# Units of 1024, 1024, 1024 and 512 columns in place of seven of 512 in the expert layer of a hybrid decoder trunk

**Trace summary.** The page is one execution under the profiler, slowest core; times in us unless marked ns, Lnnn a source line. Parts: engine busy times, 40 slices in busy tenths (PEclk is TensorE's granted clock), DMA queues, the critical chain, the costliest instruction groups (busy, mean ns, idle before and its releaser), DMA issues.

```text
span 1533.0 us, 19573 instructions
## 1 busy us (share of the span) xinstructions
PE 1408.2 (92%) x7079; PEld 1189.4 (78%) x7079; DVE 1167.9 (76%) x990; ACT 956.5 (62%) x843; POOL 168.3 (11%) x239
## 2 busy tenths in 40 slices
PE   7399898999999699999999999999999999999993
PEld 6278788998878588878878878878878877887882
DVE  5287476545466588888888888888888888889883
ACT  5134533444534477777787777777777777777771
POOL 4421499000211010000000000000000000000000
PEclk9698999999998899999999999999999999999997
DMA  8843344555442599999989989989999998998982
GB/s 306 354 123 98 122 153 144 185 192 188 150 131 69 192 365 393 370 342 394 394 321 396 393 323 394 394 321 396 394 337 380 396 383 331 394 388 333 393 329 98
DMA packets 201518, 450.62 MB, mean 294 GB/s; under 512 B 10144, under 2 KB 33152, under 8 KB 201312
## 3 DMA queue, kind: packets, MB, share of 16 engines
q1 hardware_dynamic: 198624, 442.82, 78.3%
q0 software_dynamic: 2848, 7.21, 2.0%
HBM read 427.85 MB, written 20.97 MB: 293 GB/s over the span
## 4 chain that ended last, share of the span: by engine, by line
issue 65%; PE 24%; DVE 4%; DMA 2%; SPq 2%; ACT 1%; POOL 1%; POOLq 0%; DVEq 0%
PE psum L1442 7%; PE psum L1443 7%; PE psum L1444 7%; DVE llo L989 2%; DMA ringA<-in_w_in 1%; SPq L375 1%; SPq L374 1%; PE psum L1431 1%; PE psum L1549 1%; DMA par<-in_params 1%; PE psum L1548 1%; PE psum L1506 1%; ACT lhi L767 0%; ACT xs L746 0%; POOL scratch_xg L715 0%
## 5 line engine op out<-in xcount | busy, mean ns | idle before, releaser
L1274 DVE TENSOR_TENSOR wlo<-ringM,whi 128x2048 fp32r<-128x2048 f32 x240 | 547.2, 2292 | 87.8 <-ACT whi L914 87.7
L914 ACT ACTIVATE whi<-ringM 128x2048 fp32r<-128x2048 f32 x240 | 458.4, 1916 | 93.8 <-PE psum L1444 93.7
L1442 PE MATMUL psum<-whi,xgh 128*128 128x512 f32 x896 | 354.5, 396 | 6.3 <-DVE wlo L1274 6.3
L1444 PE MATMUL psum<-whi,xgl 128*128 128x512 f32 x896 | 349.4, 390 | 0.0
L1443 PE MATMUL psum<-wlo,xgh 128*128 128x512 f32 x896 | 348.8, 389 | 0.0
L989 DVE TENSOR_TENSOR llo<-ringA,lhi 128x1024 fp32r<-128x1024 f32 x122 | 167.6, 1416 | 155.7 <-ACT lhi L767 155.4
L767 ACT ACTIVATE lhi<-ringA 128x1024 fp32r<-128x1024 f32 x122 | 122.5, 1053 | 195.2 <-PE psum L1444 154.5
L1274 DVE TENSOR_TENSOR wlo<-ringA,whi 128x2048 fp32r<-128x2048 f32 x96 | 218.9, 2292 | 21.4 <-ACT whi L914 20.7
L1442 PEld LDWEIGHTS psum<-whi,xgh 128*128 128x128 f32 x896 | 168.3, 188 | 43.3 <-DVE wlo L1274 9.2
L1444 PEld LDWEIGHTS psum<-whi,xgl 128*128 128x128 f32 x896 | 168.1, 188 | 36.0
L914 ACT ACTIVATE whi<-ringA 128x2048 fp32r<-128x2048 f32 x96 | 184.3, 1920 | 18.2 <-PE psum L1444 18.0
(11 more groups left out here) (300 smaller groups left out, 1708.7 us busy)
## 6 DMA issues: line engine op xcount, KB each, us to landing
ringM<-in_moe_w_up SPq DMA_DIRECT2D x96, 1024.0 KB, 7.7
ringM<-in_moe_w_down SPq DMA_DIRECT2D x80, 1024.0 KB, 6.9
ringM<-in_moe_w_gate SPq DMA_DIRECT2D x64, 1024.0 KB, 7.5
ringA<-in_moe_w_gate SPq DMA_DIRECT2D x48, 1024.0 KB, 6.7
ringA<-in_moe_w_down SPq DMA_DIRECT2D x32, 1024.0 KB, 7.5
ringA<-in_w_in SPq DMA_DIRECT2D x20, 1024.0 KB, 5.6
ringA<-in_moe_w_up SPq DMA_DIRECT2D x16, 1024.0 KB, 6.2
ringA<-in_ffn_w_gate SPq DMA_DIRECT2D x11, 1024.0 KB, 5.2
```

What stands on the lines that cost most here:

```text
L914: s.activation(whi[:, mt % RS, :], ringM[mt % RM], ACT.Copy).then_inc(whi_ready, 1)
L1274: v.tensor_tensor(wlo[:, mt % RS, :], ringM[mt % RM], whi[:, mt % RS, :].bitcast(F32), ALU.subtract).then_inc(wlo_ready, 1)
L1442: m(o, ah, bh, start=start, stop=False, skip_group_check=True)
L1444: return m(o, al, bh, start=False, stop=stop, skip_group_check=True)
```

**Starting point.**

- time, median of 3 runs: 1533.73 us
- profiled execution, its own time: 1534.89 us
- its span in the profile: 1533.0 us
- granted TensorE clock, mean: 0.965
- TensorE busy: 1408.2 us (92%)
- VectorE busy: 1167.9 us (76%)
- ScalarE busy: 956.5 us (62%)
- moved by DMA: 450.62 MB, mean 294 GB/s

**Reference program.**

```python
def swiglu(x, w_gate, w_up, w_down):
    return (jax.nn.silu(x @ w_gate) * (x @ w_up)) @ w_down

def moe_swiglu(x, router, w_gate, w_up, w_down):
    b, s, d = x.shape
    t = x.reshape(b * s, d)
    probs = jax.nn.softmax((t @ router).astype(jnp.float32), axis=-1)
    top_p, top_i = lax.top_k(probs, TOP_K)
    top_p = top_p / jnp.sum(top_p, axis=-1, keepdims=True)
    gates = jnp.sum(jax.nn.one_hot(top_i, N_EXPERTS, dtype=jnp.float32) * top_p[..., None], axis=1)
    out = jnp.zeros((b * s, d), jnp.float32)
    for e in range(N_EXPERTS):
        out = out + gates[:, e:e + 1] * swiglu(t, w_gate[e], w_up[e], w_down[e]).astype(jnp.float32)
    return out.astype(x.dtype).reshape(b, s, d)
```

**Patch.** The inner width is cut in units of 1024, 1024, 1024 and 512 columns. A gate or up tile of a wide unit has 256 rows and 1024 columns in place of 512 rows and 512 columns; there are 42 tiles of 1 MB per expert as before. There is one turn per unit, of 8 blocks (4 in the last). The turn of a unit stands behind the first gate tile of the next one; that of the last unit between two down tiles of the one before. silu, product and the split of the hidden block work on 1024 columns at once, in single buffers `msil` and `mh`. The output `yb` of an expert is written by one copy of ScalarE, where there was one of ScalarE and one of VectorE. The gather goes to PSUM banks 2 and 3.

```diff
-    mgu_at = lambda u: 4 if u == 0 else 6 * u + 2
-    md_at = lambda u: 6 * u + (10 if u < MU - 1 else 6)
+    NU = (MU + 1) // 2
+    UB = [min(2, MU - 2 * u) for u in range(NU)]
+    MTILES = []
+    for u in range(NU):
+        MTILES += [(kind, u, r) for kind in "gu" for r in range(2 * UB[u])]
+        if u:
+            MTILES += [("d", u - 1, r) for r in range(2 * UB[u - 1])]
+    MTILES += [("d", NU - 1, r) for r in range(2 * UB[NU - 1])]
+    assert len(MTILES) == ET
+    first_tile = lambda kind, u: MTILES.index((kind, u, 0))
+    after_tiles = lambda kind, u: first_tile(kind, u) + 2 * UB[u]
+    LAST_D = first_tile("d", NU - 1)
...
-        msil = [take(f"msil{i}", BLK, at=PG_at + BLK * i) for i in range(2)]
-        mh = take("mh", 2, BLK, at=PG_at + 2 * BLK)
+        msil = take("msil", 2 * BLK, at=PG_at)
+        mh = take("mh", 2 * BLK, at=PG_at + 2 * BLK)
+        parts = lambda u: slice(0, 8) if u < NU - 1 else slice(8, 8 + 4 * UB[u])
...
+                kind, u, r = MTILES[m]
                 if kind == "d":
-                    r0 = (4 * u + 2 * half) * P
+                    r0 = (8 * u + 2 * r) * P
                     return 2, m_down[0].rearrange("e r n -> e r n")[e, r0:r0 + 2 * P, :].rearrange(
                         "(c p) n -> p c n", p=P)
                 w = m_gate if kind == "g" else m_up
-                return 4, w[0][e, half * 4 * P:(half + 1) * 4 * P, u * BLK:(u + 1) * BLK].rearrange(
+                nk = KC // (2 * UB[u])
+                return nk, w[0][e, r * nk * P:(r + 1) * nk * P, 2 * u * BLK:(2 * u + UB[u]) * BLK].rearrange(
...
-                    sp.wait_ge(yD_ready, e + (ps * NE + 2))
                     sp.dma_start(rows_of(scr_yg)[e, ps], yb).then_inc(y_stored, 16)
 
                 with sp.Fori(0, NE - 1) as e:
@@ -465,8 +468,8 @@
                             sp.dma_start(xg, rows_of(scr_xg)[e + 1, ps]).then_inc(xg_in, 16)
                         n = m + RM
 
-                        if n != 8:
-                            sp.wait_ge(wlo_ready, e * ET + (used0 + m + 1 + (n == 7)))
+                        if n != first_tile("d", 0):
+                            sp.wait_ge(wlo_ready, e * ET + (used0 + m + 1 + (n + 1 == first_tile("d", 0))))
...
                 def silu(e, u):
 
-                    act.wait_ge(mtile_used, e * ET + (k0 + mgu_at(u)))
-                    if u >= 2:
-
-                        act.wait_ge(mh_ready, e * MU + (n0 + u - 1))
-                    s.activation(msil[u % 2], PB[u % 2], ACT.Silu).then_inc(msil_ready, 1)
+                    act.wait_ge(mtile_used, e * ET + (k0 + after_tiles("g", u)))
+                    if u:
+
+                        act.wait_ge(mh_ready, e * NU + (n0 + u))
+                    n = UB[u]
+                    s.activation(msil[:, 0:n * BLK], psum[:, 0:n, :].rearrange("p a b -> p (a b)"),
+                                 ACT.Silu).then_inc(msil_ready, 1)
 
                 def turned(e, u):
-                    act.wait_ge(mhT_ps, e * MU + (n0 + u + 1))
-                    s.activation(mhh[:, u % 2, :, :].rearrange("p a b -> p (a b)"), PB[6],
-                                 ACT.Copy).then_inc(mhh_ready, 1)
+                    act.wait_ge(mhT_ps, e * NU + (n0 + u + 1))
+                    s.activation(mhh[:, parts(u), :].rearrange("p a b -> p (a b)"),
+                                 psum[:, 6:6 + UB[u], :].rearrange("p a b -> p (a b)"), ACT.Copy).then_inc(mhh_ready, 1)
 
                 def expert(e, final):
 
                     for c in range(ET):
                         if c + RS - 1 < ET or not final:
                             high(e, c + RS - 1, ps)
-                        for u in range(MU):
-                            if mgu_at(u) == c + 1:
+                        for u in range(NU):
+                            if after_tiles("g", u) == c:
                                 silu(e, u)
-                            if u and mgu_at(u) - 2 == c + 1:
+                            if u and first_tile("g", u) + 1 == c:
                                 turned(e, u - 1)
-                        if c + 1 == ET - 2:
-                            turned(e, MU - 1)
-                            if not final:
-                                gathered(e + 1)
-                    act.wait_ge(mh_ready, e * MU + (n0 + MU))
+                        if c == LAST_D - 2:
+                            turned(e, NU - 1)
+                        if c == LAST_D - 1 and not final:
+                            gathered(e + 1)
                     act.wait_ge(mtile_used, e * ET + (k0 + ET))
                     act.wait_ge(y_stored, e * 16 + 16 * (G0 + 1))
-                    s.activation(yb[:, 0:BLK], PB[4], ACT.Copy).then_inc(yA_ready, 1)
+                    s.activation(yb, psum[:, 4:6, :].rearrange("p a b -> p (a b)"), ACT.Copy).then_inc(yA_ready, 1)
...
                 def product(e, u):
-                    dve.wait_ge(msil_ready, e * MU + (n0 + u + 1))
-                    if u >= 2:
-
-                        dve.wait_ge(mhT_ps, e * MU + (n0 + u - 1))
-                    v.tensor_tensor(mh[:, u % 2, :], msil[u % 2], PB[2 + u % 2], ALU.mult).then_inc(mh_ready, 1)
+                    dve.wait_ge(msil_ready, e * NU + (n0 + u + 1))
+                    dve.wait_ge(mtile_used, e * ET + (k0 + after_tiles("u", u)))
+                    if u:
+
+                        dve.wait_ge(mhT_ps, e * NU + (n0 + u))
+                    n = UB[u]
+                    v.tensor_tensor(mh[:, 0:n * BLK], msil[:, 0:n * BLK], psum[:, 2:2 + n, :].rearrange("p a b -> p (a b)"),
+                                    ALU.mult).then_inc(mh_ready, 1)
 
                 def turned(e, u):
-                    dve.wait_ge(mhh_ready, e * MU + (n0 + u + 1))
-                    v.tensor_tensor(mhl[:, u % 2, :, :].rearrange("p a b -> p (a b)"), PB[6],
-                                    mhh[:, u % 2, :, :].rearrange("p a b -> p (a b)").bitcast(F32),
+                    dve.wait_ge(mhh_ready, e * NU + (n0 + u + 1))
+                    v.tensor_tensor(mhl[:, parts(u), :].rearrange("p a b -> p (a b)"),
+                                    psum[:, 6:6 + UB[u], :].rearrange("p a b -> p (a b)"),
+                                    mhh[:, parts(u), :].rearrange("p a b -> p (a b)").bitcast(F32),
                                     ALU.subtract).then_inc(mhl_ready, 1)
 
                 def expert(e, final):
                     for c in range(ET):
                         if c + RS - 1 < ET or not final:
                             low(e, c + RS - 1, ps)
-                        for u in range(MU):
-                            if mgu_at(u) == c + 1:
+                        for u in range(NU):
+                            if after_tiles("u", u) == c:
                                 product(e, u)
-                            if u and mgu_at(u) - 2 == c + 1:
+                            if u and first_tile("g", u) + 1 == c:
                                 turned(e, u - 1)
-                        if c + 1 == ET - 2:
-                            turned(e, MU - 1)
-                            if not final:
-                                gathered(e + 1)
-                    dve.wait_ge(mtile_used, e * ET + (k0 + ET))
-                    dve.wait_ge(y_stored, e * 16 + 16 * (G0 + 1))
-                    v.tensor_copy(yb[:, BLK:D], PB[5]).then_inc(yD_ready, 1)
...
+                    def gate_or_up(u, which, tiles):
+                        t0, n, nk = first_tile("gu"[which], u), UB[u], KC // (2 * UB[u])
+                        for r in tiles:
+                            wh, wl = (w.rearrange("p (c n) -> p c n", c=nk) for w in came(t0 + r))
+                            for c in range(nk):
+                                kc = nk * r + c
                                 if u == 0 and which == 0:
                                     pe.wait_ge(xgl_ready, e * KC + (KC * G0 + kc + 1))
-                                last = three(PB[2 * which + u % 2], xgh[:, kc, :], xgl[:, kc, :],
-                                             wh[:, c, :], wl[:, c, :], kc == 0, kc == KC - 1)
+                                for b in range(n):
+                                    cols = slice(b * BLK, (b + 1) * BLK)
+                                    last = three(PB[2 * which + b], xgh[:, kc, :], xgl[:, kc, :],
+                                                 wh[:, c, cols], wl[:, c, cols], kc == 0, kc == KC - 1)
                             last.then_inc(mtile_used, 1)
 
                     def turn(u):
-                        pe.wait_ge(mh_ready, e * MU + (n0 + u + 1))
-                        for k in range(4):
-                            last = tr(PB[6][:, 128 * k:128 * k + 128], mh[:, u % 2, 128 * k:128 * k + 128], ident)
+                        pe.wait_ge(mh_ready, e * NU + (n0 + u + 1))
+                        for k in range(4 * UB[u]):
+                            last = tr(PB[6 + k // 4][:, 128 * (k % 4):128 * (k % 4) + 128],
```

(115 more changed lines are left out.)

**Predicted.** TensorE was taken to bound the expert stage; -1.8 + 3.0 + 0.4 = +1.6 us per expert, times 8 +12.8 us, plus 0.4 us at the end, taken as +12 us: 1545.5 us, range 1537 to 1552.

**After the run.** New time over old: 1.014, so slower.

| | before | changed |
|---|---|---|
| time, median of 4 runs | 1533.47 us | 1555.15 us |
| ratio, 95% interval | | 1.014 [1.0126, 1.0153] |
| span of the profiled execution | 1533.0 us | 1552.1 us |
| TensorE, VectorE busy | 92%, 76% | 91%, 74% |
| distance of the gathers of two experts in a row | 121.4 us, each time | 123.65 or 125.25 us, in turn |

The change costs 21.7 us, nearly twice the 12 us that were forecast. The last row is read from the gather of each expert on TensorE, 652.9 to 1381.2 us before and 651.3 to 1398.1 us after. The period of an expert grows by 3.1 us on average, and it alternates. The changed kernel reaches the first gather 1.5 us earlier and takes 2.3 us longer from the last one to its end, so of the 19.1 us by which the span grew, 18.3 us come in the six periods between.

A forecast was written before the change was run, and what follows sets the result against it.

The forecast's parts named there:

- +1.6 us per expert: Expert stage: forecast net loss per expert, from -1.8 us saved, +3.0 us new wait and +0.4 us at the boundary.
- TensorE bounds the stage; wider rows of the weights buy nothing: Expert stage: TensorE sets the time and no wait ends on a transfer, so wider weight rows alone gain nothing.
- The last turn is covered, -1.5 us per expert: Last turn: two more tiles of the previous unit and the gather cover its 1.5 us wait for mhl.
- Fewer turns save 0.3 us: Turns of an expert: three fewer, though still 28 blocks, save perhaps 0.3 us per expert.
- A wait of 3.0 us at the first turn: First turn of every expert: a 5.7 us chain to the product against 2.72 us of cover, about 3.0 us idle.
- The other turns don't wait: Turns after the first: four tiles, or two and a narrow product, stand ahead, so no wait.
- +0.4 us for the wider copy of the output `yb`: Expert boundary: the double-width yb copy ahead of the next whi lengthens the 0.9 us wait by about 0.4 us.
- The 0.4 us at the very end: End of the kernel: the last yb copy adds 0.4 us once.
- +12 us for shorter hand-overs: Whole kernel: +12.8 us over eight experts plus 0.4 us at the end, taken as +12 us as hand-overs might shorten.

**Why the prediction was wrong.**

The main cause of the outcome is the one that was forecast. In every expert TensorE stands idle for 2.75 us at the first turn, the transposes of the hidden block of unit 0. That turn has only one tile of 2.72 us ahead of it, while VectorE first makes the `wlo` (the low part) of another tile and then the product that the turn reads. With the product put ahead of that `wlo` alone the kernel took 1526.1 us, 8.9 us less than the kernel before, where the changed kernel takes 21.7 us more. With seven units of 512 and only the early turn and the late product it took 1571.9 us, 36.9 us more than before. What was wrong is the size of the sum: +1.6 us per expert was forecast, 3.1 us came.

- **TensorE bounds the stage; wider rows of the weights buy nothing.** Right. No wait of TensorE there ends on a transfer in either kernel. The weight tiles do land faster in the changed kernel (medians of 5.1 to 5.7 us against 6.2 to 7.7 us), and nothing comes of it. With the product put first, and rows just as wide, the medians are 5.8 to 7.3 us, and that kernel is the faster one.
- **The last turn is covered, -1.5 us per expert.** Right, and a little more: from the start of that turn to the next matmul it was 2.09 us and is 0.35 us, -1.74 us.
- **Fewer turns save 0.3 us.** Wrong. A turn of 8 blocks takes 0.79 us, one of 4 takes 0.35 us, and each is followed by about 0.09 us of slower start. Seven turns were 3.1 us, three wide ones and a narrow one are 3.1 us. The number of blocks counts, not the number of turns. Both savings together were put at 1.8 us and came to 1.74 us, so this miss changed little: a guess that was too high met one that was too low.
- **A wait of 3.0 us at the first turn.** Right: 2.75 us idle, 2.9 us between matmuls beyond the usual distance. The chain was built by the order of each engine's own program. The Trainium skill, TensorE: Matmul & The Clock Gate, section "Architectural detail: the array is 16× 32×32, not 1× 128×128", says that ScalarE and VectorE take their instructions strictly in order. By that rule, the trace agrees: the product starts at 937.70 us, within 0.1 us of the end of the record of `wlo`, though its inputs were there at 933.5 us.
- **The other turns don't wait.** Right: the wait occurs 8 times, once per expert.
- **At the boundary, the first tiles of the next expert, +0.4 us for the wider copy of the output `yb`.** Too small, as a second wait was missed. The wait for `wlo` there grows by 0.53 us, from 0.86 to 1.39 us. A second one, 0.48 us between matmuls (0.32 us of it idle in the record) with 0.1 us of slower start, appears five tiles later, where there was none. With the product first and the copy in two halves the first shrank by 0.43 us and the second stayed 0.48 us. So the width of the copy makes 0.43 us of the first, about what was forecast, and the second isn't the copy's. The `wlo` that the second waits for stood behind a `whi` that ScalarE began only after a table load of 1.28 us and the silu of double width, 1.03 us in place of 0.60. Both seem to be needed: before, with the load and the narrow silu (which stood elsewhere among the tiles), there was no such wait, and in the eighth expert, with the wide silu and no load, there is none either. The first wait, too, has a table load of 1.28 us in its chain, behind the copy of `yb`, and in the eighth expert, without that load, it is missing in both kernels. No run took the load away alone, so its share isn't shown. The 0.4 us at the very end didn't show: from the last matmul to the end of the span it is 23.0 us, 23.8 us before.
- **The clock wasn't in the sum at all.** This is the largest term that was missed: in four of the eight experts the granted clock fell from 2.4 to 1.2 GHz right behind the new wait, which costs 1.6 us each time, or 0.8 us per expert. With ten spare matmuls in the wait, the turn as late as ever, the kernel took 1549.1 us, 6.0 us less than the changed one, and no such stretch was left. The Trainium skill, TensorE: Matmul & The Clock Gate, section "Part 1: The HAM clock gate", says of TensorE's clock that "the default state is throttled, and activity releases the throttle". By that rule, the trace agrees in so far as the slow stretches of the expert stage stand only behind idle time: 0.427 us a matmul there, and 0.227 us behind the filled wait. No run here shows why four of the waits were followed by none.

The sum with these sizes is -1.74 + 0 + 2.9 + 0.53 + 0.58 + 0.8 = +3.1 us per expert, the 3.1 us of the trace. The step that failed is "-1.8 + 3.0 + 0.4 = +1.6 us". It put the clock behind the wait at nothing, where it costs 0.8 us per expert, and the boundary at 0.4 us, where it is 1.1 us with the second wait; the other two terms held. Taking the result down to +12 us for shorter hand-overs went the wrong way too. Eight times 3.1 us would be 24.6 us. The 21.7 us of the medians are less, in part because the eighth expert has no wait for `wlo` in either kernel and the changed kernel reaches the first gather 1.5 us earlier.

Without the wait the change as a whole is worth having: 120.7 us per expert against 121.4 us. That is not the gain of wide units as such. It comes from the last turn, which was moved ahead of two tiles (-1.74 us), and the waits at the boundary take 1.1 us of it back. Whether seven units of 512 with only the last turn moved would do better wasn't tried.

What stays open is why the clock falls behind a wait of 2.75 us in one expert and not in another.

**What to carry to other kernels.**

When a change shortens the cover between an engine's result and its use, write down for each engine what stands ahead of the producing instruction in its own program; an instruction that needs nothing of the one before it still waits for it. Here two swapped instructions were worth 30 us of 1555. A wait of the bounding engine can cost more than its length when the clock falls behind it, so look at the distance of the matmuls after each long wait. Here fewer, larger transposes of the same blocks saved nothing.

**What the runs showed of the hardware.**

- In the expert stage an idle time of TensorE of 2.75 us was followed by 1.2 GHz in four of eight experts, one of 2.7 us in the only case, and one of 3.2 us in all seven. Waits of up to 1.8 us, and those of 0.48 us behind spare matmuls, were followed by it in none.
- The granted clock came back by itself while matmuls ran. The stretches at 1.2 GHz lasted 3 to 3.5 us.
- ScalarE loaded a table for 1.28 us twice in each of the first seven experts, which run in a loop, and not in the eighth, which stands outside it. The waits of TensorE for `wlo` at the boundary (0.8 to 1.2 us before, 1.3 to 1.4 us and 0.32 us in the changed kernel) occur in the seven and not in the eighth.
- The last store of `yb` ended its wait 5.0 to 5.2 us after issue in the three runs where ScalarE alone wrote `yb`, and 7.3, 7.5 and 8.1 us after in the three where VectorE wrote half of it. What makes the difference wasn't tried.
- How fast a tile of 1 MB landed did not follow from the length of its rows alone. With all rows of 4 KB the medians were 5.1 to 5.7 us in the changed kernel (124.5 us an expert), 5.5 to 6.4 us with the wait filled (123.6 us) and 5.8 to 7.3 us with the product first (120.7 us), so they rose as the tiles were asked for faster. With gate and up rows of 2 KB they were 6.2 to 7.7 us before (121.4 us) and 6.2 to 7.6 us with the early turn (126.3 us).
